# The sample's recurrent states spread over blocks 1 to 16 of the first up-projection

### What does this kernel compute?

```python
def trunk_layer(x, mem_k, mem_v, pool_hist, pos0, S0, conv_hist, lb, ...):
    h = rmsnorm(x, ln1_g)
    u, q, fp, i, g, qx = jnp.split(h @ w_in, SPLITS, axis=-1)
    o_pool, new_pool = pool_mixer(u, pool_hist, pos0, pool_w, pool_scale)
    o_hgrn, new_S = hgrn2_mixer(q, fp, i, g, S0, lb, onorm_g)
    o_x = cross_attn(qx, mem_k, mem_v)
    x = x + jnp.concatenate([o_pool, o_hgrn, o_x], axis=-1) @ w_out
    f_out, new_conv = conv_ffn(x, conv_hist, ln2_g, w_up, conv_w, conv_b, w_down)
    return x + f_out, new_pool, new_S, new_conv

# hgrn2_scan, one step; A is the running sum of the log gates
    scores = jnp.einsum("bhtd,bhsd,bhtsd->bhts", qc, kc, decay)
    o = jnp.einsum("bhts,bhsv->bhtv", scores, vc) + jnp.einsum("bhtd,bhdv->bhtv", qc * jnp.exp(A), S)
    S = jnp.exp(A_end[:, :, 0, :])[..., None] * S + jnp.einsum("bhsd,bhsv->bhdv", kc * jnp.exp(A_end - A), vc)
```

### Which lines change?

- The state of number j-1 is done by TensorE in block j, for j from 1 to 16; before, all 16 lay in blocks 12 to 17.
- Key groups are transposed in blocks 0 to 7, scores follow a block later, values are used two groups a block in blocks 9 to 12.
- The decay of a state (`S * s_eAe`) is done by GpSimd behind its bf16 copy, ahead of VectorE's addition; the keys for the state update take the same factor (`s_kA2`). VectorE's addition stands at the head of block i + 2, the eviction of keys by ScalarE at the head of a block.
- The two halves of the scores lie in one bank, each half's matmuls together, with a wait of TensorE for the end of each half. Keys, scores and states have a bank each.
- SyncE loads the last three `wup` parts between the stores of states 11 and 12. The sample's second normalisation moves from blocks 20 and 21 into the first down-projection.

```diff
+        score_bank, key_bank, state_bank, long_bank = (Rotation(banks, [i]) for i in (4, 5, 6, 7))
...
+            for par in range(2):
+                rows = slice(par * 64, par * 64 + 64)
+                for bi in range(2):
+                    bq = 2 * g + bi
+                    for mc in range(2):
+                        for h2 in range(2):
+                            col = par * 256 + (bq % 8) * 32 + (mc * 2 + h2) * 8
+                            ins = pe.e.matmul(p[:, col:col + 8], lhsT=KTs[g % 2][rows, bi, h2, mc * 128:(mc + 1) * 128], rhs=s_qxT[rows, h2, bq * 8:bq * 8 + 8], start=True, stop=True)
+                ins.then_inc(ss_mm.tick(g, par), 1)
+                pe.wait_ge(ss_mm(g, par))
...
-            pZ = state_banks.take(pe, ('zs', i), s0_add(i))
+            pZ = state_bank.take(pe, ('zs', i), s0_set(i))
...
+                pe_sample_chunk()
+            if j <= 7:
+                pe_sample_keys(j)
             if 1 <= j <= 8:
-                pe_sample_keys(j - 1)
-            if 2 <= j <= 9:
-                pe_sample_scores(j - 2)
-            if 7 <= j <= 10:
-                pe_sample_attn(j - 7)
+                pe_sample_scores(j - 1)
+            if 1 <= j <= 16:
+                pe_sample_state(j - 1)
+            if 9 <= j <= 12:
+                pe_sample_attn(2 * j - 18)
+                pe_sample_attn(2 * j - 17)
+            if j == 9:
+                pe_sample_pool()
             if j == 10:
-                pe_sample_pool(0)
-                pe_sample_pool(1)
                 pe_sample_pool_rows()
-                pe_sample_chunk()
-            if j == 11:
-                for g in range(4, 8):
-                    pe_sample_attn(g)
-            if 12 <= j <= 17:
-                for i in range(16 * (j - 12) // 6, 16 * (j - 11) // 6):
-                    pe_sample_state(i)
-            if j == 18:
+            if j == 17:
                 pe_sample_onorm()
             if j == 19:
                 pe_sample_out()
-            if j == 21:
-                pe_norm('n2', 4, 0, state_banks)
...
         def act_sample(j):
-            if 1 <= j <= 8:
-                act_sample_keys(j - 1)
+            if j == 1:
+                act.wait_ge(kA_T(4, 0))
+                act.e.activation(out=s_kAk[:], in_=banks.of('kA', 4, 0)[:].bitcast(BF16)[:, 0:512], func=AF.Copy).then_inc(kAk_set.tick(4, 0), 1)
             if j == 5:
                 act_sample_exp(0)
...
+                if t == 0 and 1 <= j <= 8:
+                    act_sample_keys(j - 1)
...
+            dve.wait_ge(scan_set(4, 3))
+            dve.e.tensor_tensor(out=s_TH[:], in0=s_K1[:], in1=s_E2[:], op=ALU.mult)
+            dve.e.tensor_copy(out=s_eAe[:], in_=s_A[:].rearrange("p h (b t) -> p h b t", t=8)[:, :, :, 7]).then_inc(scan_set.tick(4, 'end'), 1)
+            dve.wait_ge(scan_set(4, 'end'))
+            dve.e.tensor_copy(out=s_kAT[:], in_=s_TH[:])
+            dve.e.tensor_tensor(out=s_kA2[:].rearrange("p h (b t) -> p (h b) t", t=8), in0=s_TH[:].rearrange("p h (b t) -> p (h b) t", t=8),
+                                in1=s_eAe[:].rearrange("p h b -> p (h b)").unsqueeze(2).to_broadcast([128, 64, 8]), op=ALU.mult).then_inc(decay_set.tick(4, 3), 1)
...
-            dve.wait_ge(d_s0f[i % 4](i)); dve.wait_ge(s0b_set(i)); dve.wait_ge(zs_mm(i))
-            dve.e.tensor_tensor(out=S, in0=S, in1=banks.of('zs', i)[:, :].rearrange("p (b v) -> p b v", b=4), op=ALU.add).then_inc(s0_add.tick(i), 1)
-            dve.wait_ge(s0_add(i)); dve.wait_ge(decay_set(4, 3))
-            dve.e.tensor_tensor(out=S, in0=S, in1=s_eAe[:, h, b4:b4 + 4].unsqueeze(2).to_broadcast([128, 4, 128]), op=ALU.mult).then_inc(s0_set.tick(i), 1)
+            dve.wait_ge(s0b_set(i, 'e')); dve.wait_ge(zs_mm(i))
+            dve.e.tensor_tensor(out=S, in0=S, in1=banks.of('zs', i)[:, :].rearrange("p (b v) -> p b v", b=4), op=ALU.add).then_inc(s0_set.tick(i), 1)
...
-            if 12 <= j <= 17:
-                for i in range(16 * (j - 12) // 6, 16 * (j - 11) // 6):
-                    dve_s0(i)
-                    if i + 2 < 16:
-                        dve_vblk(i + 2)
...
+                if t == 0 and 2 <= j <= 17:
+                    dve_s0(j - 2)
+                if t == 0 and j <= 15:
+                    dve_vblk(j)
...
+            h, b4, S = i // 4, (i % 4) * 4, S0f[i % 4][:]
+            pool.wait_ge(decay_set(4, 3)); pool.wait_ge(s0b_set(i))
+            pool.e.tensor_tensor(out=S, in0=S, in1=s_eAe[:, h, b4:b4 + 4].unsqueeze(2).to_broadcast([128, 4, 128]), op=ALU.mult).then_inc(s0b_set.tick(i, 'e'), 1)
...
-            for g in range(2, 8):
-                pool_keys(g)
-            for g in range(2, 6):
-                pool_values(g)
             pool_s0b(0)
             pool_s0b(1)
-            pool_values(6)
-            pool_values(7)
-            for i in range(2, 16):
-                pool_s0b(i)
-                if i + 2 < 16:
-                    pool_s0(i + 2)
+            for k in range(14):
+                if k < 6:
+                    pool_keys(k + 2)
+                pool_s0b(k + 2)
+                if 7 <= k <= 9:
+                    pool_values(2 * k - 12)
+                    pool_values(2 * k - 11)
+                if k < 12:
+                    pool_s0(k + 4)
...
-            sp.wait_ge(spo_set(1))
-            sp.e.dma_start(out=o_pool_s.rearrange("(h b) r c -> (b r) h c", h=2), in_=sp_tok[:]).then_inc(d_ops.tick(0), 16)
-            sp.wait_ge(d_ops(0)); sp.wait_ge(pool_mm(4, 1)); sp.wait_ge(av_mm(7)); sp.wait_ge(mixa_set(4, 1))
-            for r in range(8, 11):
-                sp_up(r)
             for i in range(16):
+                if i == 9:
+                    sp.wait_ge(spo_set(1))
+                    sp.e.dma_start(out=o_pool_s.rearrange("(h b) r c -> (b r) h c", h=2), in_=sp_tok[:]).then_inc(d_ops.tick(0), 16)
+                if i == 12:
+                    sp.wait_ge(d_ops(0)); sp.wait_ge(pool_mm(4, 1)); sp.wait_ge(av_mm(7)); sp.wait_ge(mixa_set(4, 1))
+                    for r in range(8, 11):
+                        sp_up(r)
```

More of the change, by code:

```diff
@@ L138, in program @@
         ffn_banks = Rotation(banks, [0, 1, 2, 3])
-        score_banks = Rotation(banks, [4, 5])
-        odd_bank = Rotation(banks, [6])
-        long_bank = Rotation(banks, [7])
+        score_bank, key_bank, state_bank, long_bank = (Rotation(banks, [i]) for i in (4, 5, 6, 7))
         mix_banks = Rotation(banks, [0, 1, 2, 3, 4, 5])
         o_banks = Rotation(banks, [6, 7])
-        state_banks = Rotation(banks, [4, 5, 6])
+        end_banks = Rotation(banks, [4, 6])
         norm_banks = Rotation(banks, [4, 5, 6, 7])
@@ L198, in program @@
         s_PT = Q("s_PT", [128, 4, 128], BF16); s_eAe = Q("s_eAe", [128, 4, 16])
-        S0b = [Q("S0b%d" % i, [128, 4, 128], BF16) for i in range(2)]; vblk = [Q("vblk%d" % i, [128, 4, 128], BF16) for i in range(2)]
+        S0b = [Q("S0b%d" % i, [128, 4, 128], BF16) for i in range(2)]; s_kA2 = Q("s_kA2", [128, 4, 128], BF16); vblk = [Q("vblk%d" % i, [128, 4, 128], BF16) for i in range(2)]
         s_GS = Q("s_GS", [128, 4, 128]); s_osq = Q("s_osq", [128, 512], BF16); s_mixT = Q("s_mixT", [128, 8, 128], BF16)
@@ L280, in program @@
         sp_T, xp_set, ks_T, kts_set = sig('sp_T'), sig('xp_set'), sig('ks_T'), sig('kts_set')
-        vblk_set, zs_mm, s0_add, s0_set, s0b_set, so_mm = sig('vblk_set'), sig('zs_mm'), sig('s0_add'), sig('s0_set'), sig('s0b_set'), sig('so_mm')
+        vblk_set, zs_mm, s0_set, s0b_set, so_mm = sig('vblk_set'), sig('zs_mm'), sig('s0_set'), sig('s0b_set'), sig('so_mm')
         ss_mm, pts_set, av_mm = sig('ss_mm'), sig('pts_set'), sig('av_mm')
@@ L517, in pe_sample_hist @@
             pe.wait_ge(d_sp(0))
-            p = odd_bank.take(pe, ('sp', 0), xp_set(1))
+            p = long_bank.take(pe, ('sp', 0), xp_set(1))
             for hh in range(2):
@@ L525, in pe_sample_keys @@
         def pe_sample_keys(g):
-            pb = odd_bank.take(pe, ('ks', g), kts_set(g))[:].bitcast(BF16)
+            pb = key_bank.take(pe, ('ks', g), kts_set(g))[:].bitcast(BF16)
             pe.wait_ge(d_k[g % 2](g))
@@ L538, in pe_sample_scores @@
             if g % 4 == 0:
-                for par in range(2):
-                    score_banks.take(pe, ('ss', g8, par), pts_set(g8, par))
-            pp = [banks.tiles[banks.at[('ss', g8, par)]] for par in range(2)]
+                score_bank.take(pe, ('ss', g8), pts_set(g8, 1))
+            p = banks.tiles[banks.at[('ss', g8)]]
             pe.wait_ge(kts_set(g)); pe.wait_ge(in_set(4, 'qx'))
[L543 to L551, removed]
+            for par in range(2):
[8 more added lines that the diff above has]
+                pe.wait_ge(ss_mm(g, par))
         def pe_sample_attn(g):
             if g == 0:
-                long_bank.take(pe, ('ao', 4, 0), mixa_set(4, 1))
+                key_bank.take(pe, ('ao', 4, 0), mixa_set(4, 1))
             p = banks.tiles[banks.at[('ao', 4, 0)]]
@@ L573, in pe_sample_attn, with pe_sample_pool @@
```

(67 more changed lines are left out.)

2 lines of the change are left out of this document (removed).

### Where does the old version spend its time?

One profiled execution on the slowest core, in us unless ns is written; L12 is line 12 of the kernel. 1 busy time (PEld: TensorE's weight loads), 2 busy tenths in 40 slices (PEclk: granted clock), 3 DMA queues, 4 the chain that ended last, 5 costly groups with the idle time before them and its releaser, 6 DMA issues.

```text
span 989.3 us, 14468 instructions; the slowest of 8 cores (974.4 to 989.3 us)
## 1 busy us (share of the span) xinstructions
PE 835.5 (84%) x4812; PEld 405.8 (41%) x4812; DVE 539.1 (54%) x1009; ACT 464.2 (47%) x746; POOL 66.5 (7%) x92
## 2 busy tenths in 40 slices
PE   2796598698798764897578799999999999998996
PEld 1243243343343452443233344444444444444663
DVE  2354654755745642544685336674466725666453
ACT  5376567567647641354115434544246423332351
POOL 3014021010000010011340000000000000000000
PEclk9989598899989986998779899999999999999998
DMA  8969999999999997942757423010421013000012
GB/s 161 211 93 169 154 120 144 146 190 133 162 186 123 153 199 262 305 158 65 234 159 204 169 107 107 3 41 1 145 69 43 1 43 128 1 1 2 1 61 104
DMA packets 73064, 117.66 MB, mean 119 GB/s; under 512 B 3911, under 2 KB 50646, under 8 KB 71552
## 3 DMA queue, kind: packets, MB, share of 16 engines
q0 software_dynamic: 44144, 38.31, 31.5%
q1 hardware_dynamic: 28848, 78.43, 25.4%
HBM read 123.19 MB, written 44.95 MB: 170 GB/s over the span
## 4 chain that ended last, share of the span: by engine, by line
PE 60%; DMA 18%; ACT 8%; DVE 7%; issue 5%; SPq 1%; POOL 0%; DVEq 0%; ACTq 0%; POOLq 0%
PE ps L705 16%; PE ps L668 14%; PE ps L672 13%; PE ps L332 7%; DMA sb_win<-w_in 5%; PE ps L473 4%; DMA x_d<-sb_xr 4%; DMA sb_kst<-k_d 2%; PE ps L685 2%; DMA sb_xn<-x_d 2%; DMA sb_xr<-x_tok 1%; DMA sb_xn<-x_tok 1%; DMA o_hgrn_s<-sb_S0f 1%; PE ps L326 1%; DVE sb_mixT L1234 1%
## 5 line engine op out<-in xcount | busy, mean ns | idle before, releaser
L668 PE MATMUL ps<-sb_hT,sb_wup 128*128 128x512 bf16 x704 | 175.4, 394 | 1.8 <-DVE sb_hT L1110 1.7
L672 PE MATMUL ps<-sb_hT,sb_wup 128*128 128x512 bf16 x704 | 168.9, 383 | 0.5 <-DVE sb_mT L1399 0.4
L1021 ACT ACTIVATE sb_cbuf<-ps,sb_prm 128x512 f32<-128x512 f32 x88 | 68.3, 776 | 193.4 <-DVE sb_mT L1399 97.3
L705 PE MATMUL ps<-sb_wdn,sb_mT 128*128 128x512 bf16 x704 | 157.1, 383 | 0.1
L332 PE MATMUL ps<-sb_hT,sb_win 128*128 128x512 bf16 x512 | 122.2, 402 | 14.2 <-DVE sb_hT L1110 9.9
L672 PEld LDWEIGHTS ps<-sb_hT,sb_wup 128*128 128x128 bf16 x704 | 69.6, 99 | 87.4 <-issue 7.8
L668 PEld LDWEIGHTS ps<-sb_hT,sb_wup 128*128 128x128 bf16 x704 | 69.5, 101 | 86.5 <-issue 11.8
L705 PEld LDWEIGHTS ps<-sb_wdn,sb_mT 128*128 128x128 bf16 x704 | 68.8, 99 | 81.2 <-issue 3.3
L332 PEld LDWEIGHTS ps<-sb_hT,sb_win 128*128 128x128 bf16 x512 | 51.8, 102 | 83.0 <-issue 30.2
L1413 DVE SCALAR_TENSOR_TENSOR sb_cbuf<-ps,sb_prm,sb_cbuf 128x510 f32<-128x510 f32 x88 | 65.9, 749 | 9.2
L1458 DVE TENSOR_TENSOR sb_xd<-ps,sb_xd 128x512 f32<-128x512 f32 x34 | 23.5, 691 | 85.2 <-PE ps L705 82.4
(11 more groups left out here) (241 smaller groups left out, 1000.4 us busy)
## 6 DMA issues: line engine op xcount, KB each, us to landing
up_d<-w_up POOLq DMA_DIRECT2D x22, 512.0 KB, 72.5
sb_wup<-up_d SPq DMA_DIRECT2D x11, 1024.0 KB, 11.6
sb_xd<-x_d SPq DMA_DIRECT2D x17, 512.0 KB, 3.4
y_tok<-sb_xd SPq DMA_DIRECT2D x17, 512.0 KB, 2.6
sb_xn<-x_tok SPq DMA_DIRECT2D x16, 512.0 KB, 12.9
sb_xr<-x_tok SPq DMA_DIRECT2D x16, 512.0 KB, 15.2
x_d<-sb_xr SPq DMA_DIRECT2D x16, 512.0 KB, 12.2
sb_xm<-x_d SPq DMA_DIRECT2D x12, 512.0 KB, 3.9
```

The lines of the kernel that those rows point to most:

```text
L668: ins = pe.e.matmul(pa[:, :], lhsT=wup[:, r, kk, o:o + 128], rhs=hT[:, kk, :], start=(kk == 0), stop=(kk == 7))
L672: ins = pe.e.matmul(pb[:, :], lhsT=wup[:, r, kk, 256 + o:256 + o + 128], rhs=hT[:, kk, :], start=(kk == 0), stop=(kk == 7))
L705: ins = pe.e.matmul(p[:, :], lhsT=m, rhs=wdn[:, kk, c * 512:(c + 1) * 512], start=(kk == 0), stop=(kk == 21))
L1021: act.e.activation(out=cbuf[j % 3][:], in_=banks.of('a', t, j)[:, :], func=AF.Identity, scale=cw(2, j), bias=cb(j)).then_inc(c_id.tick(t, ...
```

### What were the times without the change?

| what | value |
|---|---|
| time, median of 3 runs (lowest, highest) | 988.86 us (982.22, 1071.95) |
| the profiled execution: its time, its span | 990.34 us, 989.3 us |
| slowest and fastest core of it | 989.3 us (core 2), 974.4 us (core 6) |
| busy: PE, DVE, ACT, POOL | 835.5, 539.1, 464.2, 66.5 us |
| PE busy in 398 to 455 us, granted clock | 50.47 of 57 us, 0.97 |
| PE busy in 455 to 466 us, granted clock | 7.05 of 11 us, 0.81 |
| PE busy in 466 to 527 us, granted clock | 40.79 of 61 us, 0.76 |
| PE busy in 593 to 719 us (the second tile), granted clock | 125.11 of 126 us, 1.00 |
| DVE busy in 466 to 527 us | 45.71 of 61 us |
| SyncE issues its first three `wdn` loads | 406.14 us and on |
| chain that ended last, by engine | PE 60%, DMA 18%, ACT 8%, DVE 7% |

### What happened to the run time?

New time over old: 0.9914, so faster.

The changed kernel takes 978.19 us (median of 16 runs, 974.87 to 983.17) against 987.11 us of the kernel before: ratio 0.9914, 95% interval 0.9898 to 0.9931, that is 8.5 us or 0.9% less. All ratios, and the times given under the experiments, leave out executions in which some of the cores ran longer at a lower clock than the rest.

A forecast was written before the change was run, and what follows sets the result against it. TensorE sets the pace in the first up-projection: its stage ends 18 us earlier, after 19 us given back early to late keys; the moved normalisation may cost 3. Sum 15 us less: 974 us, range 958 to 990.

The forecast's parts named there:

- The waits for state copies should nearly vanish: First up-projection: TensorE's 11.7 us of waits for GpSimd's state copies nearly vanish with one state a block over 16 blocks.
- VectorE's relief: First up-projection: rival of the experiments that moving 16 multiplies from VectorE to GpSimd makes the gain; no chance given.
- The first store is queued behind the weight loads to about 432 us, and the keys of block 3 come at about 437: Block 3: state 0's store waits behind w_down loads, so GpSimd's key load is late, giving 19 us back.
- Behind block 3: 62 us of blocks, 17 of the sample's matmuls and 10 for small waits and a low clock, 89 in all: First up-projection from 437 us: 18 blocks at 3.46 us, plus 17 and 10 us, end the stage at about 526.
- The moved normalisation costs 3 us: Behind the first up-projection: the sample's normalisation, moved there, may cost 3 us.
- If the first stores didn't queue up, near 960 us: First up-projection: without the first stores queueing up, the kernel's time is near 960 us.
- Slower, by a serial cycle of 8 us a state: First up-projection: store, reload, copy, multiply stay serial; stage ends at 555, kernel at 1000 us; chance of slower 0.10.
- the likeliest of the three cases, within 2%: Whole kernel: time within 2% of before, chance 0.57; faster by over 2% had 0.33, slower 0.10.
- The term for what the new order itself adds: First up-projection behind block 3: 10 us for small waits (values, keys, drains between score halves) and a lower clock.

The follow-up runs named there:

- the first comparison: The changed kernel against the kernel before, on the chips of the main measurement: 978.19 us against 987.11 us, ratio 0.9914.

### Why the prediction held its range, and which terms missed

The prediction said 974 us (958 to 990) as the likeliest, 15 us less than before; measured were 978.19 us and 8.5 us less.

The main cause of the measured outcome has two parts. With the sample's states spread over 16 blocks, TensorE no longer waits for GpSimd's bf16 copies of the states (11.7 us before) and for the masked values that VectorE prepares for their update (8.4 us before), since each state now has a block of time for its store, reload and copy, and each masking step a block for itself. Against that, TensorE waits 15.2 us in block 3 for the keys, and its clock is low behind it. What was left is a stage (the first up-projection) 5.6 us shorter, 137.9 for 143.5. With only the key loads put ahead of the two reloads in GpSimd's list the stage was 121.3 us, and the kernel took 957.7 us on a chip where the kernel before takes 977.9: a ratio of 0.9775 instead of 0.9914. With only five other loads of SyncE's list moved behind its first stores the stage was 129.2 us and the ratio 0.9819. So the loss in block 3 needs both: a store held up in SyncE's queue, and the key loads behind it in GpSimd's list. Undoing the second left 0 to 2 us of the key wait, and undoing most of the first cut it from 15.2 to 4.9 us.

Point by point:

- **The waits for state copies should nearly vanish.** Right. Over the eight cores these waits were 9.5 to 13.6 us before; they are 0 to 1.2 us after. That the new order did it, and not VectorE's relief, is shown from both sides: the multiplies moved to GpSimd without the spreading left the stage at 143.0 us, where the waits for copies grew from 11.7 to 18.4 us, and the multiplies put back on VectorE with the spreading left it at 135.9 us, beside 135.7 and 137.9 of the whole change. What the spreading of the states does apart from the new places of keys, values and banks, no run shows.
- **The first store is queued behind the weight loads to about 432 us, and the keys of block 3 come at about 437.** Right, on the trace's clock: GpSimd is released at 431.07 and the transposes start at 435.68. Relative to the stage's start these keys moved from 19.4 to 38.1 us, so 18.7 us were given back; 19 were forecast. The wait itself is 15.2 us. The Trainium skill, page "DMA: Bandwidth & Descriptors", section "Queues, rings and completion order", says that each DMA engine takes the descriptors of a ring in order. The trace agrees: 2.5 MB taken out from in front of the store brought it from 20.5 to 11.4 us, and where the store stayed behind them at over 22 us, the keys on GpSimd's queue took 7.4 in the median.
- **Behind block 3: 62 us of blocks, 17 of the sample's matmuls and 10 for small waits and a low clock, 89 in all.** This is the step that failed, mostly by the size of its last term. The eight cores show 99.8 us in the median, and the slowest 101.4. Of these 101.4, 62.3 are the 18 blocks at full clock. Small waits are 10.6: 2.4 for ScalarE's exponentials, 1.8 and 1.2 for VectorE's rows of the pooling and of the output matmul, 1.2 for values, 1.1 for the late up-projection weights, 1.8 for the drain behind the scores, and 1.1 for two others. The low clock is 6.0: blocks 4, 6 and 11 take 6.11, 5.14 and 5.14 us for 3.46. The wait between the halves of six score groups is 2.9, at 0.84 us for 0.36. The other 19.6 are the sample's matmuls. The allowance of 10 us for waits and clock met 19.5 us, and the 17 us of matmuls were 19.6. These two, 9.5 and 2.6 us, are nearly the whole miss of this step, 101.4 us for 89. The forecast put the stage's end at 526 us of the trace, and it ended at 537.08.
- **The moved normalisation costs 3 us.** Wrong, it cost nothing to be seen: the first down-projection takes 49.3 us for 49.2 before. TensorE waits 1.18 us and 2.39 us there, where one wait of 5.15 us stood before.
- **If the first stores didn't queue up, near 960 us.** That is 29 us less than before, and no run shows it. With the first store at 11.4 instead of 20.5 us the ratio of 0.9819 is 18 us less, about 969 us on the scale of the first comparison. With the stores as late as ever, but only reloads behind them, the ratio of 0.9775 is 22 us less, about 965.
- **Slower, by a serial cycle of 8 us a state.** It didn't happen. GpSimd's multiply takes 1.03 to 1.32 us, and TensorE's waits for copies are 1.2 us at most on any core. The Trainium skill, page "GPSIMD Engine Reference", section "Elementwise — side-by-side cycle accounting", has some 2.6 cycles an element for two inputs; for 512 elements at the page's 1.2 GHz that is an estimate of 1.1 us, and the trace agrees.

The range held the time, and the likeliest of the three cases, within 2%, came. The total came out nearer than its parts, and that is luck. The stage was to become 18 us shorter and became 5.6 shorter in the median of the cores, some 12 us short of the forecast. The total missed by only 6.5, since the 3 us of the normalisation weren't paid and some 3 us more appeared ahead of the stage, for which the prediction had no term and whose cause is open.

The term for what the new order itself adds was sized by feel, while each of its waits could have been listed from the diff. The fifth of the eight groups is now scored in the same block in which ScalarE empties the scores' bank by its exponentials, one block earlier than before, and TensorE waits 1.4 us for them. ScalarE's timeline around it:

```profile
449.91 1.28 ACT L980 ACT_TABLE_LOAD   x1
451.20 0.66 ACT L980 ACTIVATE sb_PTs<-ps 128x256 bf16<-128x256 f32 x2
```

The exponentials themselves take 0.66 us; the 1.28 us ahead of them are a table load (ACT_TABLE_LOAD). And each half of a score group ends in a wait of TensorE for itself. That wait has a reason that the diff doesn't state: the Trainium skill, page "PSUM — Partial Sum Buffer", section "PSUM bank collisions raise a hardware error", quotes that different row tiles can't access one bank at the same time and that software has to keep them apart. Before, the halves had a bank each and no such wait. No run here let them overlap in one bank, so that rule wasn't tried.

### What carries over to other kernels?

When a chain of store, reload and compute is spread out to start earlier, look at what stands ahead of it at the new place: in the queue that carries its stores, and behind it in the list of the engine that waits for them. An engine that issues loads in order should issue those that nothing holds back ahead of one that waits for a store; here that alone was worth 14 to 17 us of a stage of 138. Taking work from an engine beside a binding cycle can move the wait and not the end: here the multiplies moved from VectorE to GpSimd turned 11.7 and 8.4 us of waits into 18.4 and 3.8.

### What did the runs show of the hardware?

A short wait can cost more than its length. The timeline after, TensorE, around block 6:

```profile
452.00 0.83 PE L547 MATMUL ps<-sb_s_qxT,sb_KTs 64*128 64x8 bf16 x16 [1.39 <-ACT sb_PTs L980]
...
453.72 3.30 PE L664 MATMUL ps<-sb_hT,sb_wup 128*128 128x512 bf16 x8
456.81 2.21 PE L668 MATMUL ps<-sb_hT,sb_wup 128*128 128x512 bf16 x8
```

Behind a wait of 1.39 us and a group of small matmuls the block's main matmuls take 5.14 us instead of 3.46, at a granted clock of 0.67: 1.7 us on top of the wait's 1.39. Not every short wait does this: behind those of 1.18 us for values, 1.14 for weights and 1.23 for VectorE's rows the main matmuls take their usual time. The stretches of the changed kernel (busy us of each engine, then the granted clock, DMA share and GB/s) show the long wait:

```profile
397.00:419.00 22.00, 18.95 (x139) 10.13 (x138) 12.89 (x27) 8.31 (x11) 2.51 (x3) 0.92 0.99 297
419.00:436.00 17.00, 1.78 (x11) 0.84 (x10) 4.87 (x11) 1.19 (x2) 4.28 (x6) 0.63 0.76 227
436.00:537.00 101.00, 89.16 (x651) 43.55 (x649) 58.97 (x110) 42.73 (x58) 34.67 (x43) 0.93 0.54 168
```

In the stretch of the long wait the granted clock is 0.63 in the mean, a mix of its two levels of 2.4 and 1.2 GHz, and the block behind the wait, with 6.11 us for 3.46, has 0.56. The DMA engines are 0.99 busy in the stage's first 22 us. That is where the early stores have to pass.

GpSimd and VectorE get in each other's way in one kind of step and not in the other. VectorE's masking of values reads and writes bf16 in SBUF; its convolution steps are in f32, and one of their two tensors comes from PSUM (TensorE's output memory). Timelines of the changed kernel, both engines together:

```profile
461.69 0.68 DVE L1325 TENSOR_TENSOR sb_vblk<-sb_s_vtk,sb_cst 128x512 bf16<-128x512 bf16 x1
...
502.92 1.03 POOL L1577 TENSOR_TENSOR sb_S0f<-sb_S0f,sb_s_eAe 128x512 f32<-128x512 f32 x1 [0.15 <-POOL sb_S0b L1573]
503.26 1.24 DVE L1325 TENSOR_TENSOR sb_vblk<-sb_s_vtk,sb_cst 128x512 bf16<-128x512 bf16 x1
...
505.33 0.75 DVE L1411 SCALAR_TENSOR_TENSOR sb_cbuf<-ps,sb_prm,sb_cbuf 128x510 f32<-128x510 f32 x1
```

All seven of GpSimd's multiplies that start within a masking step take 1.31 or 1.32 us (the one at 461.96, for instance), and the other nine 1.03 or 1.04. The one masking step that starts within a multiply takes 1.24 us instead of 0.68. The convolution steps keep their 0.74 and 0.75 us beside a multiply, as before the change. This isn't where the stage's time went: TensorE waits at most 0.2 us for a masking step, on any core.
